# Attention: probabilities turned by a product with a diagonal of inverse sums and gates

**Profiler page.** The page is one execution under the profiler, slowest core; times in us unless marked ns, Lnnn a source line. Parts: engine busy times, 40 slices in busy tenths (PEclk is TensorE's granted clock), DMA queues, the critical chain, the costliest instruction groups (busy, mean ns, idle before and its releaser), DMA issues.

```text
span 1901.7 us, 27960 instructions
## 1 busy us (share of the span) xinstructions
PE 1815.5 (95%) x11788; PEld 1412.9 (74%) x11788; DVE 934.0 (49%) x1473; ACT 699.1 (37%) x1062; POOL 134.3 (7%) x109
## 2 busy tenths in 40 slices
PE   5899999989999998999999999899888899999999
PEld 2656665768888886788888887555788688888887
DVE  4277885363434344444344444445754644524442
ACT  4225557342323233332132334577321443312321
POOL 0023344200000002000000010000000110000000
PEclk9999989999999999999999999999999999999999
DMA  9772100212322322233223312111000222322231
GB/s 383 260 255 88 51 12 34 89 45 100 100 92 96 100 100 78 78 103 118 68 100 110 101 67 86 59 34 44 24 4 4 77 90 100 117 83 89 100 127 39
DMA packets 44476, 176.17 MB, mean 93 GB/s; under 512 B 5568, under 2 KB 5824, under 8 KB 41024
## 3 DMA queue, kind: packets, MB, share of 16 engines
q1 hardware_dynamic: 44352, 174.39, 26.8%
HBM read 168.34 MB, written 2.10 MB: 90 GB/s over the span
## 4 chain that ended last, share of the span: by engine, by line
PE 87%; DVE 6%; DMA 3%; ACT 2%; issue 1%; SPq 0%; DVEq 0%; ACTq 0%
PE bank L365 24%; PE bank L367 23%; PE bank L366 23%; PE bank L521 2%; PE bank L537 2%; PE bank L553 2%; PE bank L730 1%; DMA arena<-ada_late 1%; DMA arena<-ada 1%; PE bank L871 1%; PE bank L888 1%; PE bank L879 1%; DMA ring<-m_w_v 1%; DVE arena L2074 1%; PE bank L435 1%
## 5 line engine op out<-in xcount | busy, mean ns | idle before, releaser
L1596 DVE TENSOR_TENSOR wsp<-ring,wsp 128x1024 fp32r<-128x1024 f32 (+2 forms) x244 | 313.5, 1287 | 434.7 <-ACT wsp L1102 434.6
L365 PE MATMUL bank<-hs,wsp 128*128 128x512 f32 x1160 | 471.0, 406 | 13.7 <-DVE hs L1851 5.3
L1102 ACT ACTIVATE wsp<-ring 128x1024 fp32r<-128x1024 f32 (+2 forms) x244 | 268.7, 1103 | 577.6 <-PE bank L367 572.7
L367 PE MATMUL bank<-hs,wsp 128*128 128x512 f32 x1160 | 453.8, 391 | 0.0
L366 PE MATMUL bank<-hs,wsp 128*128 128x512 f32 x1160 | 453.7, 391 | 0.0
L365 PEld LDWEIGHTS bank<-hs,wsp 128*128 128x128 f32 x1160 | 218.9, 189 | 83.2 <-issue 30.4
L366 PEld LDWEIGHTS bank<-hs,wsp 128*128 128x128 f32 x1160 | 219.2, 189 | 49.0 <-issue 5.7
L367 PEld LDWEIGHTS bank<-hs,wsp 128*128 128x128 f32 x1160 | 218.8, 189 | 46.7
L365 PE MATMUL bank<-hids,wsp 128*128 128x512 f32 x608 | 236.5, 389 | 0.0
L366 PE MATMUL bank<-hids,wsp 128*128 128x512 f32 x608 | 236.5, 389 | 0.0
L367 PE MATMUL bank<-hids,wsp 128*128 128x512 f32 x608 | 236.5, 389 | 0.0
(11 more groups left out here) (343 smaller groups left out, 2100.3 us busy)
## 6 DMA issues: line engine op xcount, KB each, us to landing
ring<-m_gate SPq DMA_DIRECT2D x44, 512.0 KB, 3.5
ring<-m_up SPq DMA_DIRECT2D x44, 512.0 KB, 3.4
ring<-m_down SPq DMA_DIRECT2D x32, 704.0 KB, 4.0
ring<-m_w_in SPq DMA_DIRECT2D x38, 512.0 KB, 3.5
arena<-ada_late SPq DMA_DIRECT2D x16, 1024.0 KB, 6.6
ring<-m_w_up SPq DMA_DIRECT2D x32, 512.0 KB, 3.4
ring<-m_w_down SPq DMA_DIRECT2D x32, 512.0 KB, 3.4
ring<-m_w_out SPq DMA_DIRECT2D x16, 512.0 KB, 3.6
```

The lines of the kernel that those rows point to most:

```text
L365: pe.matmul(out, lhs[0], rhs[0], start=start, stop=False)
L367: return pe.matmul(out, lhs[1], rhs[0], start=False, stop=stop)
L1102: act.activation(wsp[:, s % SPLIT, 0, 0:size], ring[:, i % RING, 0:size], ACT.Copy)\
L1596: dve.tensor_tensor(wsp[:, s % SPLIT, 1, 0:size], ring[:, i % RING, 0:size], wsp[:, s % SPLIT, 0, 0:size].bitcast(F32), ALU.subtract).then ...
```

**Timings so far.**

| what | value |
| --- | --- |
| median of 3 runs | 1904.88 us (1904.34 to 1906.65) |
| profiled execution | 1903.48 us, its span 1901.7 us |
| granted TensorE clock, mean | 0.985 of full speed |
| busy, share of the span | PE 95%, DVE 49%, ACT 37%, POOL 7% |
| chain that ended last | PE 87%, DVE 6%, DMA 3%, ACT 2%, issue 1% |

**Reference program.**

```python
p = masked_softmax(s, mask)          # exp(s - max) / sum, for each query
o = einsum('bgrqs,bsgd->bgrqd', p, v)
...
o = g[..., 0:1] * o_cmp + g[..., 1:2] * o_slc + g[..., 2:3] * o_win    # a gate per query, head and branch
```

**Change tried.** The probabilities stay unscaled. GpSimd multiplies the identity with the inverse sum of each query (and its gate), which gives a 128x128 diagonal for each head; TensorE multiplies the unscaled probabilities with it, as an ordinary float32 product, where it had transposed scaled ones. The diagonals have two buffers: one is new, one takes the place of `c32`, which was used earlier. VectorE's and GpSimd's multiplications of the probabilities are gone.

```diff
--- before.py
+++ after.py
@@ -188,6 +188,8 @@
         omka, _ = at("omka", [P, 4])
         ends, _ = at("ends", [P, 4, NCH])
         c32, _ = at("c32", [P, KD, 32])
+        dgb, _ = at("dgb", [P, 2, P])
+        diag = [c32[:, :, :].rearrange("p k n -> p (k n)").rearrange("p (e n) -> p e n", e=2), dgb[:, :, :]]
         ropein, ropet, relu_t = tmp[:, 0:2, :], tmp[:, 2:4, :], tmp[:, 4:6, :]
         bank = ctx.enter_context(nc.psum_tensor("bank", [P, 8, T], F32))
 
@@ -532,10 +534,10 @@
                     else:
                         b, c = 4 + e, 0
                         claim(b, "probT", turned_at[p] - 1 + e)
-                    pe.wait_ge(S(("probs_scaled", "pool_scaled")[e]), p + 1)
+                    pe.wait_ge(S("diag"), 2 * p + e + 1)
                     for k in range(t + 1):
-                        mm = pe.transpose(bank[:, b, (c + k) * P:(c + k + 1) * P], soft[p % 4][:, e, k * P:(k + 1) * P],
-                                          const("ident"))
+                        mm = pe.matmul(bank[:, b, (c + k) * P:(c + k + 1) * P], soft[p % 4][:, e, k * P:(k + 1) * P],
+                                       diag[p % 2][:, e, :], start=True, stop=True)
                     if t >= 2 or e == 1:
                         mm.then_inc(S("probs_turned"), 1)
 
@@ -1761,16 +1763,9 @@
                 n = 2 * (p % 2)
                 dve.wait_ge(S("probs"), 2 * p + 2)
                 if p >= 2:
-                    dve.wait_ge(S("pool_scaled"), p - 1)
+                    dve.wait_ge(S("diag"), 2 * (p - 1))
                 dve.reciprocal(rsum[:, n:n + 2], ssum[:, n:n + 2]).then_inc(S("recip"), 1)
                 own("recip")
-                v, r = soft[p % 4][:, 0, 0:(t + 1) * P], rsum[:, n:n + 1]
-                gate = 3 * head(br, i, 0) + br + 1
-                if br < 2:
-                    ins = dve.tensor_scalar(v, v, r, gates[:, t, gate:gate + 1], ALU.mult, ALU.mult)
-                else:
-                    ins = dve.tensor_scalar(v, v, r, None, ALU.mult)
-                ins.then_inc(S("probs_scaled"), 1)
 
             def outputs(n):
                 dve.wait_ge(S("oT_hi"), n + 1)
@@ -2247,14 +2242,17 @@
                         do(pool.tensor_tensor(turned, turned, sin, ALU.mult))
                     if part == 2:
                         pool.tensor_tensor(proj[:, m, :], proj[:, m, :], turned, ALU.add).then_inc(S("roped"), 1)
-                v, r = soft[p % 4][:, 1, 0:(t + 1) * P], rsum[:, 2 * (p % 2) + 1:2 * (p % 2) + 2]
-                gate = 3 * head(br, i, 1) + br + 1
                 pool.wait_ge(S("recip"), p + 1)
-                if br < 2:
-                    ins = pool.tensor_scalar(v, v, r, gates[:, t, gate:gate + 1], ALU.mult, ALU.mult)
-                else:
-                    ins = pool.tensor_scalar(v, v, r, None, ALU.mult)
-                ins.then_inc(S("pool_scaled"), 1)
+                if p >= 2:
+                    pool.wait_ge(S("probs_turned"), turned_at[p - 2])
+                for e in range(2):
+                    v, r = diag[p % 2][:, e, :], rsum[:, 2 * (p % 2) + e:2 * (p % 2) + e + 1]
+                    gate = 3 * head(br, i, e) + br + 1
+                    if br < 2:
+                        ins = pool.tensor_scalar(v, const("ident"), r, gates[:, t, gate:gate + 1], ALU.mult, ALU.mult)
+                    else:
+                        ins = pool.tensor_scalar(v, const("ident"), r, None, ALU.mult)
+                    ins.then_inc(S("diag"), 1)
 
             for tag in LATE[:3]:
                 add_squares(tag)
```

**Predicted.** The prediction took TensorE to bound the first block's attention for most of its 176 us. It summed 1904.9 + 26 - 7 - 5 to about 1918 us, with 1908 to 1930 us for 8 times in 10.

**After the run.** The edit cost 1.3% of the run time.

The changed kernel took 1929.97 us (median of 4 runs, 1922.40 to 1933.97) against 1904.61 us before. The ratio is 1.0129, 95% interval 1.0095 to 1.0162: slower by 25 us. Timed again beside the experiments it took 1927.35 us against 1905.22 us, ratio 1.0114, interval 1.0093 to 1.0134. The first timing lies at the very edge of the forecast range, 0.03 us inside its upper end of 1930 us.

The account below looks back on a forecast made before the run.

Parts of the forecast that it names:

- 240 more records: On TensorE in the first block's attention: products leave two records each, 0.108 us apart, adding 26 us of TensorE time.
- GpSimd's diagonals: In the first block's attention: about 2 x 0.52 us a pair, needed over 2 to 4 us later, off the path.
- about 7 us of it back: In the first block's attention: most of the score products' 9.5 us wait for VectorE's masking returns, about 7 us.
- the last 20 pairs: Attention pairs without projection products between them: 5 us of the 11 us added vanish in gaps or a higher clock.
- The rival: First block's attention: VectorE waits vanish (9.5 us), clock stays high (8), last pairs swallow 11: about 1902 us; no separate chance.

**Why the prediction was right, and where its terms failed.**

The main cause of the measured outcome: an ordinary float32 product of a 128x128 piece with a 128x128 matrix leaves two TensorE records where the transpose leaves one, in a stage that TensorE bounds. With that product put into the kernel before, against the identity and with no other change, the kernel took 1928.39 us against 1905.22 us before, as much as the whole change (1927.35 us beside it). With the transpose put back into the changed kernel, all diagonals still built and the scale thereby left out of the result, it took 1904.60 us. The other half of the change, moving the scale, made no difference that could be measured.

- The prediction said that a transpose leaves one record and a product two, and that 240 more records at 0.108 us are 26 us of TensorE time. Right: 480 records, 0.112 us apart, 27.7 us more. The Trainium skill, "FP8 and Floating Point Precision", section "TensorE Precision Notes", says that true FP32 takes four passes through the array. The trace shows two records for each product; it does not show passes, and the time agrees only if a record holds two of them. The Trainium skill, "TensorE: Matmul & The Clock Gate", section "Terms", calls the transpose mode four times faster for FP32. Here 0.108 us stood against 0.224 us, a factor of 2.1, and the measurement decides.
- It said that GpSimd's diagonals would stay off the path. Right: with all diagonals built but transposes in place of products, the time was that of before, ratio 0.9997 (0.9985 to 1.0008), and in the trace of the changed kernel no TensorE instruction waits for a diagonal.
- It took the 9.5 us for which the score products waited on VectorE's masks for a debt of VectorE's multiplications, and expected about 7 us of it back once they were gone. This step failed. The 9.5 us are idle time of the weight loads, and most of it passed while earlier matmuls still ran: the score matmuls themselves waited 2.9 us for the masks, and in the whole attention the matmuls stood idle for 7.1 of 184.0 us. With the multiplications gone and transposes kept, weight loads waited 8.6 us and matmuls 4.0 us for the masks. Of VectorE's 18 us of freed time, 8.5 us became waiting for scores (13.9 to 22.4 us). The attention was 1.4 us shorter, and the kernel took the time of before. With the diagonals shrunk to 4 columns as well it was again the same (ratio 0.9996, 0.9983 to 1.0010).
- It expected 5 us of what the change adds to the last 20 pairs to vanish in gaps of TensorE or in a clock that stays high. The clock did stay high, and the size was off in both directions. In the attention 27.7 us of work cost 19.3 us; of the 8.4 us absorbed, about 6.7 us were clock by estimate, as the granted share rose from 0.94 to 0.98. The gaps gave almost nothing: TensorE's matmuls stood idle for 7.1 us before and 6.8 us after. And 5 to 7 us were given back behind the attention: the code there is unchanged, and it took 1573.2 us before and 1578.0 and 1580.1 us in two profiles of the changed kernel. The net is 1 to 4 us, not 5.
- The three terms, 26, -7 and -5 us, sum to 14 us, which gives 1918.9 us and not the 1918 us that was written; measured were 25 us (22 us in the second timing). The 7 us are the main miss: without them the sum is 1926 us. The direction held by its mechanism. That the first timing, 1929.97 us, fell inside the stated range, which ends at 1930 us, was luck. The rival, in which waits and clock swallow all, needed the same relief that was not there.

**What to carry to other kernels.**

Price a float32 product against a transpose of the same shape by records, not by shape: exchanging them doubles the TensorE time, and a scale folded into the turn is not free. Do not count an engine's waits for another as time that comes back when that other is relieved. Look first at whether it is the weight loads that wait while matmuls still run (9.5 us here) or the matmuls themselves (2.9 us), and test the relief alone. If the other engine's work costs nothing already, as VectorE's 0.29 to 0.55 us for each pair did here, there is nothing to move.

**What the runs showed of the hardware that was not expected.**

With two records for each piece the granted clock of the attention was higher, whatever their kind. The granted share of the full clock (PEclk) was 0.94 before, 0.95 in the two kernels with single transposes and no scaling on VectorE, and 0.97 to 0.99 in the four profiles with two records for each piece, doubled transposes among them (0.98). TensorE was busy for 96% of this stretch before (176.9 of 184.0 us) and 97% in the changed kernel (196.5 of 203.3 us), so why the clock was higher is not shown. The Trainium skill, "TensorE: Matmul & The Clock Gate", section "Part 4: PE-mode transpose", says that a transpose does not count as busy for the clock in the same way. The profile with doubled transposes shows no sign of that here, though other matmuls run between them.

Time was lost in unchanged code, a thousand microseconds later. What follows the attention (the span less the end of the attention) took 1573.2, 1574.9 and 1574.7 us with one record for each piece, and 1578.0, 1579.4, 1579.8 and 1580.1 us with two. Most of the difference lies in one stretch, the recurrence of the second block and the work just behind it. In the lines below stand start and end, length, busy time and count of PE, PEld, DVE, ACT and POOL, then PEclk, DMA share and GB/s. Before:

```profile
1400.00:1560.00 160.00, 144.14 (x2773) 122.42 (x2768) 82.25 (x124) 52.42 (x80) 10.48 (x6) 0.99 0.14 46
...
1413.00:1423.00 10.00, 7.69 (x285) 7.10 (x285) 3.82 (x9) 2.69 (x6) 0.00 (x0) 1.00 0.02 5
```

changed:

```profile
1422.10:1585.80 163.70, 145.42 (x2773) 123.72 (x2769) 82.27 (x124) 52.54 (x80) 10.48 (x6) 0.98 0.13 45
...
1436.00:1446.00 10.00, 7.87 (x236) 7.23 (x232) 3.61 (x8) 1.69 (x4) 0.00 (x0) 0.83 0.01 3
```

and with the product against the identity:

```profile
1431.00:1441.00 10.00, 7.87 (x234) 7.06 (x231) 3.16 (x7) 2.32 (x5) 0.00 (x0) 0.83 0.01 3
```

The same stretch took 160.1 us in both other kernels with one record, and 165.7, 165.4 and 164.5 us in the other three profiles with two. Two things differ in it. One is the clock. In the 10 us shown, PEclk is 1.00 before and 0.83 in the others: half of full speed, or 1.2 GHz, for a part of the stretch, and so it is in all four profiles with two records. The other is a wait of TensorE for VectorE (total us, times, longest), before:

```profile
PEld bank L943 <- issue: 3.9, 2, 2.0
...
PEld bank L960 <- DVE wal L2119: 1.0, 1, 1.0
```

and changed (L945, L949 and L962 are L943, L947 and L960 of before):

```profile
PEld bank L949 <- issue: 3.4, 2, 1.9
...
PEld bank L962 <- DVE wal L2114: 2.7, 2, 1.8
...
PEld bank L945 <- issue: 1.9, 1, 1.9
```

The wait of the weight loads of L960 for VectorE is 1.0 us in all three profiles with one record and 2.7 us in all four with two. "issue" is a pause in which TensorE waits for nothing that the profile shows. In the same four profiles one pause of about 2 us has moved from L943 to L947. These kernels have a longer attention, and they also have 240 more matmuls and 240 more weight loads ahead of this stretch on TensorE. Which of the two moves the pause and the clock stays open; it was not tried.
